# A two-block transformer kernel: the scan's norm factor moved behind its projection, paired 512-column q/k matmuls, and trimmed pooling columns

## What was changed

1. The scan's norm factor is no longer applied to the scan's output before the projection. The gain is applied in the split itself (`yb_high` on ScalarE, `yb_low` on VectorE), and the factor per token is multiplied in where the projection's result is gated (`gated`, kind BB). The squares are summed over the 8 feature tiles by one VectorE reduction (`yb_sums`), and TensorE sums its result over the partitions in two matmuls instead of 16 (`scan_mean`, now behind `attn_turn` in the hook of GA2). The spread is gone.
2. Block 2's q and k groups have form D: high weights are held once and move the high and the low activations side by side (512 columns), low weights move the high activations (256 columns). The result is in two halves of a bank, two banks a group; ScalarE copies one half, VectorE adds the other.
3. The pooling matmuls move only the columns that their bands reach.

```diff
@@ -29,7 +29,7 @@
                 else:
                     if name == "DN" and n == 0:
                         ring = [bank for bank in ring if bank not in spare]
-                    used = ring[:2] if form == "W" else ring[:1]
+                    used = ring[:2] if form in "WD" else ring[:1]
                 ring = [bank for bank in ring if bank not in used] + [bank for bank in used if bank in ring]
             groups.append(dict(name=f"{name}{n}", kind=name, n=n, kt=kt[sub] if form == "W" else kt, cols=cols, form=form, taker=taker,
                                k0=sum(kt[:sub]) if form == "W" else 0, c0=n // parts * 512 if form == "W" else 0, tile=tile(n), banks=used, bank=used[0],
@@ -97,8 +97,8 @@
     plan2 = lambda ring: plan_block([
         ("PU", 2, 8, 256, const(A_H), "B", "act"),
         ("PU", (2, 3), (4, 4), 512, const(A_XG[0]), "W", "act"),
-        ("Q", 6, 8, 256, const(A_H), "A", "act"),
-        ("K", 6, 8, 256, const(A_H), "A", "act"),
+        ("Q", 6, 8, 256, const(A_H), "D", "dve"),
+        ("K", 6, 8, 256, const(A_H), "D", "dve"),
 
         *[(kind, ms, {"WP": 2, "WB": (4,)}.get(kind, (4, 4)), 256 if kind == "WP" else 512, tile, "A" if kind == "WP" else "W", taker)
           for kind, ms, tile, taker in (
@@ -148,8 +148,8 @@
         raw = nc.alloc_sbuf_tensor_at("w_raw", [P, LOW, SLOT], f32, offset=-(-nc.sbuf_base // 32) * 32)
         wlo = sb("w_low", [P, LOW, SLOT], f32r)
         whi = sb("w_hi", [P, HIGH, SLOT], f32r)
-        ahi = sb("act_hi", [P, 30, S], f32r)
-        alo = sb("act_lo", [P, 30, S], f32r)
+        both = sb("act", [P, 2, 30, S], f32r)
+        ahi, alo = both[:, 0, :, :], both[:, 1, :, :]
         x = sb("x", [P, TT, D])
         g01 = sb("gates_01", [P, 2 * KD, S])
         ug = sb("spatial_uv", [P, KD, S])
@@ -291,7 +291,7 @@
 
         def first_tile_count(q):
 
-            return sum(o["form"] == "W" and o["closes"] > 0 for _, _, _, o in GROUPS[:q + 1])
+            return sum(o["form"] in "WD" and o["closes"] > 0 for _, _, _, o in GROUPS[:q + 1])
 
         def loaded_count(q):
 
@@ -618,6 +618,29 @@
                         last = products(g, at_group(b, i, n), t, range(g["kt"]), True, True, g["tile"])
                 last.then_inc(group_done, 1)
 
+            def proj_double(b, i, n, G):
+
+                g, q = G[n], at_group(b, i, n)
+                hi, lo = group_view(whi, q % HIGH, g), group_view(wlo, q % LOW, g)
+                proj_waits(b, i, n, G)
+                for t in range(TT):
+                    if t == 1:
+                        bank_wait(b, i, n, g["banks"][1])
+                    o = PJ[:, g["banks"][t], :].rearrange("p (a t) -> p a t", a=2)
+                    for k in range(g["kt"]):
+                        if t == 0 and k == FRONT[g["kt"]]:
+                            pe.wait_ge(w_lo_back, q + 1)
+                        end = k == g["kt"] - 1
+                        wh, wl = hi[:, k, t * P:(t + 1) * P], lo[:, k, t * P:(t + 1) * P]
+                        if end:
+                            mm(o[:, 1, :], wl, ahi[:, g["tile"] + k, :], start=False, stop=False, skip_group_check=True)
+                        last = mm(o, wh, both[:, :, g["tile"] + k, :], start=k == 0, stop=end, skip_group_check=True)
+                        if not end:
+                            mm(o[:, 1, :], wl, ahi[:, g["tile"] + k, :], start=False, stop=False, skip_group_check=True)
+                    if t == 0:
+                        last.then_inc(step("first_tile"), 1)
+                last.then_inc(group_done, 1)
+
             def pair_products(b, i, n, G, half, bank_at, a0):
 
 
@@ -675,10 +698,9 @@
 
             def scan_mean(i):
 
-                pe.wait_ge(step("yb_sq"), i + 1)
+                pe.wait_ge(step("yb_sum"), i + 1)
                 for tt in range(TT):
-                    for k in range(KD):
-                        last = mm(pC[:, S + tt:S + tt + 1], sq8[:, k, tt * P:(tt + 1) * P], ones[:, 0:1], start=k == 0, stop=k == KD - 1)
+                    last = mm(pC[:, S + tt:S + tt + 1], rstd_all[:, tt * P:(tt + 1) * P], ones[:, 0:1], start=True, stop=True)
                 last.then_inc(step("yb_ms"), 1)
 
             def spread(ready, value, tile, done):
@@ -824,6 +846,8 @@
                 firsts = {"XBC0": first(0), "PU0": first(0), "UP0": first(1)}
                 if G[n]["form"] == "W":
                     proj_wide(b, i, n, G)
+                elif G[n]["form"] == "D":
+                    proj_double(b, i, n, G)
                 elif G[n]["name"] in firsts:
                     first_pair(b, i, n, G, *firsts[G[n]["name"]])
                 elif n == 0 or G[n - 1]["name"] not in firsts:
@@ -845,8 +869,7 @@
                     V0=lambda: (scan_state(i, 0), scan_out(i, 0, 0), scan_rows(i, 0, 1)),
                     Z0=lambda: (scan_state(i, 1), scan_out(i, 0, 1)), Z1=lambda: scan_open(i, 1), Z2=lambda: scan_rows(i, 1, 0),
                     GV0=lambda: (scan_out(i, 1, 0), scan_rows(i, 1, 1)), GV1=lambda: gate_turn(i), GU0=lambda: scan_out(i, 1, 1),
-                    GU1=lambda: gate_mix(i), GA1=lambda: scan_mean(i),
-                    GA2=lambda: (spread("yb_rstd", i + 1, yrstd, "yb_spread"), attn_turn(i)), GA3=lambda: attn_scores(i, 0), GB1=lambda: attn_wturn(i, 0),
+                    GU1=lambda: gate_mix(i), GA2=lambda: (attn_turn(i), scan_mean(i)), GA3=lambda: attn_scores(i, 0), GB1=lambda: attn_wturn(i, 0),
                     GB2=lambda: attn_out(i, 0), GB3=lambda: attn_scores(i, 1), GC3=lambda: attn_wturn(i, 1),
                     BA0=lambda: attn_out(i, 1), BB1=lambda: attn_oturn(i))
                 before = dict(BA0="ya_ready", BB0="yb_ready", BC0="yc_ready")
@@ -865,9 +888,9 @@
                 pe.wait_ge(step("par_in2"), i * 32 + 32)
                 for k in range(KD):
                     for s in range(TT):
-                        t0 = max(s * P - MAX_WINDOW // 2, 0)
-                        last = mm(PS[:, k // 2, (k % 2) * S + t0:(k % 2 + 1) * S], uview[:, s, k * P:(k + 1) * P],
-                                  band(s)[:, (k // 2) * S + t0:(k // 2 + 1) * S], start=s == 0, stop=s == TT - 1)
+                        t0, t1 = max(s * P - MAX_WINDOW // 2, 0), min((s + 1) * P + MAX_WINDOW // 2, S)
+                        last = mm(PS[:, k // 2, (k % 2) * S + t0:(k % 2) * S + t1], uview[:, s, k * P:(k + 1) * P],
+                                  band(s)[:, (k // 2) * S + t0:(k // 2) * S + t1], start=s == 0, stop=s == TT - 1, skip_group_check=True)
                 last.then_inc(step("pooled"), 1)
 
             uview = ug[:, :, :].rearrange("p k t -> p (k t)").rearrange("p (a c) -> p a c", a=TT)
@@ -1105,6 +1128,11 @@
                 def yb_square():
                     squares(1, i, "yz_ready", "yb_sq", xbc[:, 0:8, :])
 
+                def yb_high():
+                    for k in range(KD):
+                        last = A(ahi[:, A_YB + k, :], xbc[:, k, :], ACT.Copy, scale=col(1, "sg", k))
+                    last.then_inc(step("yb_hi"), 1)
+
                 def qk_square():
                     act.wait_ge(step("y_ready"), i * 4 + 4)
                     act.wait_ge(step("qk_in"), i + 1)
@@ -1112,6 +1140,7 @@
 
                 def qk_copy():
                     act.wait_ge(step("qk_turned"), i + 1)
+                    act.wait_ge(step("yb_sum"), i + 1)
                     A(qkT, PS[:, 0:4, :].rearrange("p a (j t) -> p (a j) t", t=S), ACT.Copy).then_inc(step("qkT_ready"), 1)
 
                 def attn_exp(qt):
@@ -1138,9 +1167,8 @@
                     Z2=lambda: rows_exp(1, 0), GV0=lambda: rows_exp(1, 1), GV1=gm_square, GU0=qk_square,
                     GU1=lambda: (small_root(i, "qk_sums", qs, 64, "qk_root"), yb_square()),
                     GA0=lambda: split_high(i, "ya32_ready", i + 1, slice(A_YA, A_YA + 4), uu, "ya_hi"),
-                    GA1=lambda: root("yb_ms", i + 1, pC[:, S:S + TT], yrstd, "yb_root"),
-                    GA3=lambda: (split_high(i, "yb32_ready", i + 1, slice(A_YB, A_YB + 8), xbc[:, 0:8, :], "yb_hi"), attn_exp(0)), GB3=lambda: attn_exp(1), BA0=o_square,
-                    BA1=lambda: small_root(i, "o_sums", os_, P, "o_root"))
+                    GA1=yb_high, GA3=lambda: attn_exp(0), GB3=lambda: attn_exp(1), BA0=o_square,
+                    BA1=lambda: (root("yb_ms", i + 1, pC[:, S:S + TT], yrstd, "yb_root"), small_root(i, "o_sums", os_, P, "o_root")))
 
                 def take(n, g):
                     kind, m = g["kind"], g["n"]
@@ -1277,14 +1305,16 @@
                     if kind == "PU" and m < 2:
                         act.wait_ge(step("rstd_ready"), layer(2, i) * 2 + 1)
                         A(uview[:, m, 0:512], bank(g), ACT.Copy, scale=rstd[:, m:m + 1]).then_inc(taken["act"], 1)
-                    elif kind == "Q":
-                        if m == 0:
+                    elif kind in ("Q", "K"):
+                        into = xbc if kind == "Q" else g01
+                        if (kind, m) == ("Q", 0):
```

(50 more changed lines are left out.)

## What the kernel has to compute

```python
def mamba2_mixer(z, xbc, ...):
    ...
    return rmsnorm(y * jax.nn.silu(z), norm_g)          # y_b, 256 x 1024
...
merged = (g[:, :, 0] * (y_a @ w_branch_a[layer])
          + g[:, :, 1] * (y_b @ w_branch_b[layer])
          + g[:, :, 2] * (y_c @ w_branch_c[layer]))
x = x + merged @ w_out[layer]
```

```python
u, q, k, v, g_pool, g_attn = jnp.split(xn @ w_in, SPLITS, axis=-1)   # u 1024, q/k/v 1536 each
ug = u.reshape(B, S, POOL_GROUPS, POOL_GROUP_DIM)
pooled = jnp.stack([_centred_mean(ug[:, :, gi], w) for gi, w in enumerate((2, 4, 8, 16))], axis=2) - ug
...
o_g, lse_g = _dilated_group(q[:, :, hs], k[:, :, hs], v[:, :, hs], bias, window, dilation)
```

## Where the time went without the edit

| | |
|---|---|
| median of three runs | 1883.37 us (1882.82 to 1884.94) |
| profiled execution, own time | 1884.68 us |
| its span | 1882.9 us |
| granted TensorE clock, mean | 0.996 |
| TensorE busy (matmuls) | 1856.5 us, 99% |
| VectorE busy | 1272.0 us, 68% |
| ScalarE busy | 1024.8 us, 54% |
| DMA | 174 GB/s of reads and writes over the span |
| one group's weight split, ScalarE / VectorE | 1.86 us / 1.20 + 1.17 us (means) |
| VectorE sum over 2048 elements (L1612) | 2.28 us |
| VectorE scaling of the scan, 8 x 256 elements (L1607), a layer | 3.22 us |
| VectorE split of the scan, 2048 elements (L1412) | 2.29 us |

### Its profile

One profiled execution on the slowest core, in us unless ns is written; L12 is line 12 of the kernel. 1 busy time (PEld: TensorE's weight loads), 2 busy tenths in 40 slices (PEclk: granted clock), 3 DMA queues, 4 the chain that ended last, 5 costly groups with the idle time before them and its releaser, 6 DMA issues.

```text
span 1882.9 us, 28739 instructions
## 1 busy us (share of the span) xinstructions
PE 1856.5 (99%) x11878; PEld 1681.3 (89%) x11878; DVE 1272.0 (68%) x1729; ACT 1024.8 (54%) x1147; POOL 0.6 (0%) x7
## 2 busy tenths in 40 slices
PE   7999999999999999999999999999999999999998
PEld 7898788998899878899989988899988998889997
DVE  6767777986686777798756356677656355577654
ACT  5646745655465755465545356555544456555543
POOL 0000000000000000000000000000000000000000
PEclk9999999999999999999999999999999999999999
DMA  7766555555776755555565466465556556555552
GB/s 190 206 148 142 157 179 193 189 179 192 162 167 143 165 138 179 186 195 180 172 211 163 146 207 199 159 201 179 181 185 197 163 180 201 173 162 180 187 180 101
DMA packets 253018, 330.28 MB, mean 175 GB/s; under 512 B 25748, under 2 KB 165280, under 8 KB 252888
## 3 DMA queue, kind: packets, MB, share of 16 engines
q1 hardware_dynamic: 252768, 328.36, 58.3%
q10 hardware_dynamic: 120, 0.09, 0.0%
HBM read 327.33 MB, written 1.09 MB: 174 GB/s over the span
## 4 chain that ended last, share of the span: by engine, by line
PE 86%; DVE 7%; ACT 2%; DVEq 2%; DMA 2%; issue 1%; SPq 0%; ACTq 0%
PE psum L561 35%; PE psum L573 14%; PE psum L575 14%; PE psum L574 14%; PE psum L641 2%; DMA w_raw<-in_w_in 2%; DVE w_low L386 1%; DVEq L1341 1%; ACT w_hi L394 1%; DVE tmp L1370 1%; DVE w_low L387 1%; PE psum L728 1%; DVE act_lo L1412 1%; PE psum L673 1%; PE psum L869 1%
## 5 line engine op out<-in xcount | busy, mean ns | idle before, releaser
L394 ACT ACTIVATE w_hi<-w_raw 128x2048 fp32r<-128x2048 f32 (+2 forms) x312 | 579.3, 1857 | 328.4 <-PE psum L575 275.2
L386 DVE TENSOR_TENSOR w_low<-w_raw,w_hi 128x1024 fp32r<-128x1024 f32 (+1 forms) x312 | 375.2, 1203 | 358.0 <-ACT w_hi L394 350.3
L561 PE MATMUL psum<-act_hi,w_hi 128*128 128x256 f32 x2016 | 574.9, 285 | 1.6 <-DVE w_low L386 1.1
L561 PE MATMUL psum<-act_lo,w_hi 128*128 128x256 f32 x2016 | 572.1, 284 | 0.0
L561 PE MATMUL psum<-act_hi,w_low 128*128 128x256 f32 x2016 | 572.1, 284 | 0.0
L573 PE MATMUL psum<-w_hi,act_hi 128*128 128x512 f32 x1280 | 506.5, 396 | 1.4 <-DVE w_low L386 1.4
L575 PE MATMUL psum<-w_hi,act_lo 128*128 128x512 f32 x1280 | 499.5, 390 | 0.0
L574 PE MATMUL psum<-w_low,act_hi 128*128 128x512 f32 x1280 | 499.1, 390 | 0.0
L561 PEld LDWEIGHTS psum<-act_hi,w_hi 128*128 128x128 f32 x2016 | 388.6, 193 | 3.4 <-DVE w_low L386 1.5
L561 PEld LDWEIGHTS psum<-act_lo,w_hi 128*128 128x128 f32 x2016 | 388.8, 193 | 0.2
L561 PEld LDWEIGHTS psum<-act_hi,w_low 128*128 128x128 f32 x2016 | 388.6, 193 | 0.0
(11 more groups left out here) (228 smaller groups left out, 1331.1 us busy)
## 6 DMA issues: line engine op xcount, KB each, us to landing
w_raw<-in_w_in SPq DMA_DIRECT2D x124, 1024.0 KB, 6.0
w_raw<-in_ffn_w_up SPq DMA_DIRECT2D x40, 1024.0 KB, 5.1
w_raw<-in_w_up SPq DMA_DIRECT2D x40, 1024.0 KB, 5.1
w_raw<-in_ffn_w_down SPq DMA_DIRECT2D x16, 1024.0 KB, 5.1
w_raw<-in_w_down SPq DMA_DIRECT2D x16, 1024.0 KB, 5.0
w_raw<-in_w_branch_b SPq DMA_DIRECT2D x8, 1024.0 KB, 5.0
w_raw<-in_w_out SPq DMA_DIRECT2D x8, 1024.0 KB, 4.9
w_raw<-in_w_a SPq DMA_DIRECT2D x8, 1024.0 KB, 5.4
```

Of the source, the lines that this page charges most:

```text
L386: dve.tensor_tensor(lo[:, 0:cut, :], of[:, 0:cut, :], hi[:, 0:cut, :], ALU.subtract).then_inc(w_lo_front, 1)
L394: act.activation(group_view(whi, q % HIGH, g), group_view(raw, q % LOW, g), ACT.Copy).then_inc(w_hi, 1)
L561: last = mm(o, held, moved, start=start and k == ks[0] and m == 0, stop=stop and k == ks[-1] and m == 2, skip_group_check=shared)
```

## Timing with the edit

About level: a run takes 0.18% less time than it did.

| | before | after |
|---|---|---|
| median | 1883.34 us (16 runs, 1882.02 to 1885.10) | 1879.63 us (16 runs, 1877.22 to 1881.62) |
| ratio | 1 | 0.9982, 95% interval 0.9975 to 0.9989 |
| span of the profiled execution | 1882.9 us | 1877.3 us |
| TensorE busy | 1856.5 us | 1844.6 us |
| VectorE busy | 1272.0 us | 1293.5 us |

The kernel is 3.7 us faster, a third of what was forecast. TensorE is busy for 12 us less, but the span of the profiled execution shrank by 5.6 us only. The first place to look is where TensorE waits (engine, line, releaser: us in total, times, longest us); both of these rows are new.

What follows compares the result with a forecast made beforehand. TensorE, busy 99% of the span, was taken to set the end. Savings of 5.1 (q/k), 3.2 (pooling) and 3.6 us (scan) sum to 11.9 us from 1883.4, so 1871.5 us, range 1866.5 to 1877.5.

Steps and rivals of the forecast that it cites:

- the q/k matmuls of block 2: Block 2's q/k groups: 32 matmuls instead of 48 at 13 ns each save 0.21 us a group, 5.1 us over 24 groups.
- the trimmed pooling: Block 2's pooling: 2176 of 3136 columns a layer remain, saving 1.6 us a layer, 3.2 us.
- the scan part: Scan's norm: 5.8 us a layer removed, nearly cancelled by new waits; 3.6 us gained in two layers.
- two new waits: TensorE in each layer's scan norm: 2.8 us for rotated q/k and another 2.8 us for VectorE's new sums.
- the second wait: TensorE after the q/k turn: 2.8 us for VectorE's sums, which stand behind a weight split ending at 182.1.
- The length of the reduction: VectorE's new sums in the scan's norm, behind a weight split: about 2.3 us.
- the wait for the attention weights: Scan part, each layer: this 1.81 us wait goes, as scaling and split no longer stand before the weights.
- The danger that was named: Block 2: q/k banks come free late, 0.7 us wait in each of 24 groups, making 1888 us; slower had chance 0.03.

## Afterwards

### Why the forecast fell short

The kernel got 3.7 us faster (ratio 0.9982, 0.9975 to 0.9989), and 11.9 us was forecast, from three terms: 5.1 us from the q/k matmuls of block 2, now in pairs of a long and a short one, 3.2 us from the trimmed pooling, and 3.6 us from the scan part, that is the scan's norm factor moved behind its projection.

**The main cause: the scan part costs about 2 us instead of giving 3.6 us.** With that part alone put back to its old form the kernel took 1877.3 us, less than the 1879.6 us with the change. The change takes 5.8 us of work and waiting off TensorE in each layer, but puts two new waits in their place: 2.87 us for the rotated q/k, and 2.4 us in layer 0 and 4.0 us in layer 1 for VectorE's sums. The forecast had foreseen both waits, at 2.8 us each, and that they would nearly cancel the gain. The first came out as forecast. The step that failed is the price of the second wait and of what stands behind it; two things were wrong in it.

1. *The length of the reduction.* The forecast took about 2.3 us for VectorE's new sums; a reduction of the same 2048 elements elsewhere in the kernel takes 2.28 us. The new one takes 3.60 us. With the squares stored so that it reads in order it took 2.29 us, so the price is the stride of 1 KB between the numbers of one sum. The Trainium skill agrees ("SBUF — State Buffer", section "Door 1: The DMA port swizzle"): accesses that leave a 16-byte line each time pay a penalty, and four float32 numbers fit into one line. The sums came 1.3 us later in each layer, 2.6 us in two; in layer 1, where the turn ran at full pace, the wait was 3.98 us and not 2.8.
2. *The clock behind the waits.* The forecast costed waits by their length and the work behind them at full speed. The clock's price was left out of the sum without a reason. Behind the two waits, with only the q/k turn (TensorE's transposes of q and k for the attention, about 1.7 us) between them, the granted clock was 0.66 over 5 us of layer 0 and 0.51 over 6 us of layer 1, that is partly and almost wholly at 1.2 GHz, and the next gate group (24 matmuls of 512 columns) took 7.2 and 8.4 us to the next work instead of 5.6. In layer 0 the clock had fallen behind the first wait already, to 0.50 in the turn. With unused matmuls filling the waits the clock stayed at 1.00, the group took 5.7 us in both layers, and the kernel took 1876.1 us, 3.5 us less. The Trainium skill says the same ("TensorE: Matmul & The Clock Gate", section "What's actually happening"): the clock is gated by how busy TensorE has been, at 1.2 or 2.4 GHz.

Together these are 2.6 + 3.5 = 6.1 us, against 5.4 to 5.9 us between the 3.6 us gain forecast and the 1.8 to 2.3 us loss measured. That they match so well is in part luck, as the two are not independent: with the squares in order, which shortens the wait alone, the kernel took 1874.6 us, 5.0 us less and not 2.6, and in its trace one of the two gate groups ran at full clock. Each of the two causes is shown by a run of its own; how the loss divides between them is not shown. The remaining step, the wait for the attention weights (1.8 us a layer), went as forecast: it is gone.

That the order of waiting decided this, and not the work, is shown by the kernel in which the two small matmuls over the sums stand some gate groups later, where the sums have long been ready: 1869.5 us, 10.1 us less, with the same instructions, and 13.3 us less than the kernel before beside it. The idea of the scan part was sound; its order in TensorE's program was not.

**The q/k pairs: right mechanism, wrong size.** The forecast took 13 ns as the price of a matmul beside its columns, and so 0.21 us a group and 5.1 us in all. A group fell from 5.75 to 5.64 us only, 0.11 to 0.12 us, 2.6 to 2.9 us in all; TensorE did not wait in these groups, so it is the pace itself. A group of 16 pairs thus costs 0.352 us a pair (0.235 us for the long matmul and 0.117 us for the short one), where groups of one size had given 0.227 and 0.120 us, 0.347 us a pair. That accounts for 0.08 us of the 0.09 to 0.10 us missed in a group. With the sizes apart a bank of 16 matmuls took 2.79 us instead of 2.82; with the two halves of the columns adjacent in memory it stayed at 2.82. Why 512 columns then still take 0.230 us and not 0.227 is open.

**The pooling: as forecast.** 5.31 us became 3.71 us in layer 0, 3.2 us in both layers, in proportion to the columns.

**The danger that was named, banks of q/k coming free late, did not come about:** in 61 us of these groups in layer 0 TensorE was busy for 61 us, and its list of waits has none in either layer.

By the medians block 2 gives 5.5 to 6.0 us (1877.3 us with the scan part as before, against 1882.8 us beside it and 1883.3 us beside the kernel after) and the scan part takes 1.8 to 2.3 us back, which leaves the 3.7 us measured. The single pair of traces puts the loss of the scan part at 4.0 us; the slumps of the clock do not fall in the same places in every trace, so one trace does not give their mean price.

### What to carry to other kernels

A wait of TensorE costs its own length and can cost clock in the work behind it. So when a change trades matmul work for a wait on another engine, place the consumer where its data has long been ready, if the result is not needed sooner. Price a reduction by a row with the same stride, not only the same number of elements. A price per matmul read from a stretch of equal matmuls need not hold when sizes are mixed: here it promised 0.21 us a group and 0.11 to 0.12 us came.

### What the runs showed of the hardware

- VectorE's reduction of 2048 float32 elements took 3.60 us with 1 KB between the numbers of one sum (3.6 to 3.8 us over the kernels that have it) and 2.29 us with them in order; ScalarE's square of 2048 elements took 1.90 us writing in order and 4.2 us writing every eighth number.
- Behind waits of 2.9 and 2.4 us, with the q/k turn between them, the granted clock was 0.66 in layer 0, and it was 0.50 in the turn itself, behind the first wait alone. With the sums moved away the clock behind the single wait of 2.88 us was 1.00. So a wait of this length sometimes costs clock and sometimes not: the turn behind it ran slowly in 5 of the 10 layers of the five kernels that have the wait. With unused matmuls in the waits the clock stayed at 1.00 in both layers.
- The clock also fell behind 16 sums of one column each, with TensorE never idle by the profile: 0.72 in the 6 us behind them in layer 1 of the kernel before, while in layer 0 of the same execution the matmuls behind them kept their pace.
